# Mixer gate applied early, step-size products by pairs of channel blocks, gathered rows' operations dealt out over the last expert job

**Profiler page.** The page is one execution under the profiler, slowest core; times in us unless marked ns, Lnnn a source line. Parts: engine busy times, 40 slices in busy tenths (PEclk is TensorE's granted clock), DMA queues, the critical chain, the costliest instruction groups (busy, mean ns, idle before and its releaser), DMA issues.

```text
span 2134.7 us, 27513 instructions
## 1 busy us (share of the span) xinstructions
PE 2029.3 (95%) x10098; PEld 1639.8 (77%) x10098; DVE 1568.1 (73%) x1515; ACT 1104.0 (52%) x1131; POOL 87.3 (4%) x69
## 2 busy tenths in 40 slices
PE   5999899999999899989888999999999999999997
PEld 4766678888888778857747888888888888888885
DVE  3675576666663586769637888888888879788898
ACT  4463422222222433422216777776877777777774
POOL 0001000000000100025200000000000000000100
PEclk9999999999999999999998999999999999999998
DMA  9362354344532122412045999999999999999994
GB/s 342 117 237 85 114 184 172 130 158 144 178 137 79 60 79 80 150 67 80 31 177 212 377 348 379 343 380 375 352 376 352 373 347 379 346 379 377 355 393 163
DMA packets 238186, 501.95 MB, mean 235 GB/s; under 512 B 10584, under 2 KB 51976, under 8 KB 238120
## 3 DMA queue, kind: packets, MB, share of 16 engines
q1 hardware_dynamic: 231976, 490.46, 63.7%
q0 software_dynamic: 1904, 5.89, 0.7%
q10 hardware_dynamic: 4240, 4.70, 0.6%
HBM read 494.71 MB, written 6.31 MB: 235 GB/s over the span
## 4 chain that ended last, share of the span: by engine, by line
PE 61%; issue 25%; DVE 9%; ACT 2%; DMA 1%; POOL 1%; SPq 0%; ACTq 0%; DVEq 0%; POOLq 0%
PE PS L2419 13%; PE PS L2423 13%; PE PS L2422 13%; PE PS L2001 4%; PE PS L2003 4%; PE PS L2002 4%; PE PS L1941 3%; PE PS L2367 3%; DVE m_lo L1719 2%; PE PS L2095 1%; PE PS L2462 1%; DMA w_raw<-in_attn_w_qkv 1%; PE PS L2304 1%; PE PS L2345 1%; PE PS L1954 1%
## 5 line engine op out<-in xcount | busy, mean ns | idle before, releaser
L1719 DVE TENSOR_TENSOR m_lo<-m_raw,m_hi 128x2048 fp32r<-128x2048 f32 x336 | 752.1, 2287 | 141.7 <-ACT m_hi L1054 140.9
L1054 ACT ACTIVATE m_hi<-m_raw 128x2048 fp32r<-128x2048 f32 x336 | 622.5, 1908 | 70.6 <-DMA m_raw<-in_moe_w_gate 41.8
L2419 PE MATMUL PS<-m_hi,xe_hi 128*128 128x512 f32 x896 | 351.6, 392 | 9.9 <-DVE m_lo L1719 5.8
L2422 PE MATMUL PS<-m_lo,xe_hi 128*128 128x512 f32 x896 | 349.7, 390 | 0.0
L2423 PE MATMUL PS<-m_hi,xe_lo 128*128 128x512 f32 x896 | 349.7, 390 | 0.0
L2419 PEld LDWEIGHTS PS<-m_hi,xe_hi 128*128 128x128 f32 x896 | 168.7, 188 | 48.2 <-DVE m_lo L1719 9.4
L2423 PEld LDWEIGHTS PS<-m_hi,xe_lo 128*128 128x128 f32 x896 | 168.8, 188 | 35.4
L2422 PEld LDWEIGHTS PS<-m_lo,xe_hi 128*128 128x128 f32 x896 | 168.8, 188 | 34.5
L2419 PE MATMUL PS<-m_hi,hT_hi 128*128 128x512 f32 x448 | 180.2, 402 | 2.9 <-DVE hT_lo L1894 2.9
L2001 PE MATMUL PS<-a_hi,f_hi 128*128 128x512 f32 x448 | 175.4, 391 | 2.0 <-DVE a_lo L1403 2.0
L2423 PE MATMUL PS<-m_hi,hT_lo 128*128 128x512 f32 x448 | 175.5, 392 | 0.0
(11 more groups left out here) (342 smaller groups left out, 3155.5 us busy)
## 6 DMA issues: line engine op xcount, KB each, us to landing
m_raw<-in_moe_w_gate SPq DMA_DIRECT2D x112, 1024.0 KB, 5.3
m_raw<-in_moe_w_up SPq DMA_DIRECT2D x112, 1024.0 KB, 5.7
m_raw<-in_moe_w_down SPq DMA_DIRECT2D x112, 1024.0 KB, 5.3
slab<-in_w_mod SPq DMA_DIRECT2D x19, 2048.0 KB, 9.8
s_raw<-in_ssd_w_in SPq DMA_DIRECT2D x20, 1024.0 KB, 5.2
f_raw<-in_ffn_w_gate SPq DMA_DIRECT2D x14, 1024.0 KB, 4.9
f_raw<-in_ffn_w_up SPq DMA_DIRECT2D x14, 1024.0 KB, 5.1
f_raw<-in_ffn_w_down SPq DMA_DIRECT2D x14, 1024.0 KB, 4.9
```

The lines of the kernel that those rows point to most:

```text
L1054: nc.scalar.activation(m_hi[:, v % HS_, :], m_raw[:, v % RS, :], ACT.Copy).then_inc(moe_hi, 1)
L1719: nc.vector.tensor_tensor(m_lo[:, v % RS, :], m_raw[:, v % RS, :], m_hi[:, v % HS_, :].bitcast(F32), ALU.subtract)\
L2419: ins = nc.tensor.matmul(bank, hi, w_hi, start=start, stop=False)
L2422: nc.tensor.matmul(bank, hi, w_lo, start=False, stop=False)
```

**Old kernel.**

| | us |
|---|---|
| median of 3 runs | 2137.63 (2136.73 to 2139.88) |
| the profiled execution's own time | 2136.72 |
| its span in the profile | 2134.7 |
| TensorE (PE) busy | 2029.3 (95%) |
| VectorE (DVE) busy | 1568.1 (73%) |
| ScalarE (ACT) busy | 1104.0 (52%) |
| GpSimd (POOL) busy | 87.3 (4%) |
| mean granted TensorE clock | 0.978 |

**Computes.**

```python
# end of layer 0: the MLP's sum is gated by the modulation and added to the residual
f = _swiglu(tokens, ffn_w_gate[k], ffn_w_up[k], ffn_w_down[k])      # d_ff 3584
h_lat = h_lat + g2_l * f[:, f.shape[1] - n_lat:]
h_ctx = h_ctx + g2_c * f[:, :f.shape[1] - n_lat]
# start of layer 1: norm, modulation, projections; dt are 64 step sizes per token
a = _modulate(_rms_norm(h, norm1_g[i]), sh1, sc1)
z, xbc, dt = jnp.split(a @ w_in, [SSD_D_INNER, SSD_D_INNER + SSD_CONV_CH], axis=-1)
dt_f = jax.nn.softplus(dt[..., :SSD_N_HEADS] + dt_bias_f)
# experts: a token's output is the sum of two gated expert outputs
out = out + gates[..., e:e + 1] * _swiglu(x, w_gate[e], w_up[e], w_down[e])
h_lat = h_lat + g2_l * out
return _rms_norm(h_lat, final_g)
```

**Change tried.** Four edits. (1) In the last slice of the dense MLP, the sum of the first six slices is gated and added to `H` by GpSimd at the slice's start. The last slice's first down half is gated from PSUM into `facc` by VectorE and added to `H` by GpSimd; its second half is gated from PSUM into a temporary and added to `H` by VectorE, bank by bank. (2) The modulation columns of the next layer (`next_columns`) are read after the normed tokens instead of between the mean square and its root's reciprocal. (3) The step-size products go over pairs of channel blocks in the outer loop, and each pair signals; VectorE writes that pair's `a_lo` then. The first `rest_scan` comes after the modulated tokens instead of before them, and `dt_`'s bias is added after `a_lo`. (4) The gathered rows' operations of the last job come one tile at a time: gating after D 1 and D 3, adding after D 2 and D 4.

```diff
@@ -635,13 +637,16 @@
             pool.wait_ge(h_ready, T)
             pool.memset(facc, 0.0).then_inc(facc_zero, 1)
 
-            for i, t in enumerate(range(0, T, 2)):
-                pool.wait_ge(facc_done, i + 1)
+            pool.wait_ge(facc_done, 1)
+            for t in range(T):
                 pool.tensor_tensor(facc[:, t, :], facc[:, t, :], modb[:, 3 if t < CT else 2, :], ALU.mult).then_inc(facc_gated, 1)
-                pool.wait_ge(facc_gated, i + 1)
-
-                pool.wait_ge(h_ready, T + t)
-                pool.tensor_tensor(H[:, t, :], H[:, t, :], facc[:, t, :], ALU.add).then_inc(h_ready, 1)
+                pool.wait_ge(facc_gated, t + 1)
+                pool.tensor_tensor(H[:, t, :], H[:, t, :], facc[:, t, :], ALU.add).then_inc(facc_added, 1)
+
+            for t in range(T):
+                pool.wait_ge(facc_done, t + 2)
+                pool.wait_ge(facc_added, T + t)
+                pool.tensor_tensor(H[:, t, :], H[:, t, :], facc[:, t, :], ALU.add).then_inc(facc_added, 1)
 
             pool.wait_ge(v_full, v0["norm2"] + 4)
             pool.wait_ge(a_full, a0["norm2"] + 4)
@@ -1430,18 +1435,38 @@
                     f = facc[:, t, hf * N:hf * N + N]
                     nc.vector.tensor_tensor(f, f, v_bank(g), ALU.add).then_inc(v_free, 1)
 
+            def sums_done():
+                dve.wait_ge(v_free, v0["ffn"] + NFV * (FC - 1))
+                dve.sem_inc(facc_done, 1)
+
             def last_down():
 
-                for t in range(T):
-                    add_down(1, (2 * t, 2 * t + 1), FC - 1)
-                    dve.wait_ge(v_free, v0["ffn"] + NFV * (FC - 1) + 4 + 2 * T + 2 * t + 2)
-                    if t % 2 == 0:
+                for j in range(2 * T):
+                    t, hf = j // 2, j % 2
+                    g = v0["ffn"] + NFV * (FC - 1) + 4 + j
+                    dve.wait_ge(facc_added, t + 1)
+                    dve.wait_ge(v_full, g + 1)
+                    nc.vector.tensor_tensor(facc[:, t, hf * N:hf * N + N], v_bank(g - NFV * (FC - 1)),
+                                            modb[:, 3 if t < CT else 2, hf * N:hf * N + N], ALU.mult).then_inc(v_free, 1)
+                    if hf:
+                        dve.wait_ge(v_free, g + 1)
                         dve.sem_inc(facc_done, 1)
-                    else:
-                        step(nc.vector.tensor_tensor(facc[:, t, :], facc[:, t, :], modb[:, 3 if t < CT else 2, :], ALU.mult))
-
-                        dve.wait_ge(h_ready, T + t)
-                        nc.vector.tensor_tensor(H[:, t, :], H[:, t, :], facc[:, t, :], ALU.add).then_inc(h_ready, 1)
+                for j in range(2 * T):
+                    t, hf = j // 2, j % 2
+                    g = v0["ffn"] + NFV * (FC - 1) + 4 + 2 * T + j
+                    c_ = slice(hf * N, hf * N + N)
+                    dve.wait_ge(v_full, g + 1)
+                    if j >= 4:
+                        dve.wait_ge(down_gated, j - 3)
+                    nc.vector.tensor_tensor(mod_unit[:, j % 4, :], v_bank(g - NFV * (FC - 1)),
+                                            modb[:, 3 if t < CT else 2, c_], ALU.mult).then_inc(v_free, 1)
+                    dve.wait_ge(facc_added, T + t + 1)
+                    dve.wait_ge(v_free, g + 1)
+                    ins = nc.vector.tensor_tensor(H[:, t, c_], H[:, t, c_], mod_unit[:, j % 4, :], ALU.add)
+                    ins.then_inc(h_ready if hf else down_gated, 1)
+                    if hf:
+                        dve.wait_ge(h_ready, T + t + 1)
+                        dve.sem_inc(down_gated, 1)
 
             def mod_sum(second, k0, i):
 
...
@@ -1468,6 +1493,8 @@
                 rest_weights(3, ip, p)
                 if more:
                     mod_sum(0, 0, i)
+                else:
+                    sums_done()
                 hidden(0, i)
                 rest_hidden(0, i)
                 if more:
@@ -1486,11 +1513,9 @@
                 rest_hidden(3, i)
                 if more:
                     rest_weights(6, ip, p)
-                add_down(0, range(T), i)
-                if more:
+                    add_down(0, range(T), i)
                     rest_weights(7, ip, p)
-                add_down(0, range(T, 2 * T), i)
-                if more:
+                    add_down(0, range(T, 2 * T), i)
                     add_down(1, range(2 * T), i)
                     rest_weights(8, ip, p)
 
...
@@ -1523,19 +1548,20 @@
                 norm_gain(1, 1)
                 dve.sem_inc(modc_ready, 1)
 
-            norm_dve(2, before_root=next_columns, after_tokens=lambda: rest_scan(0))
+            norm_dve(2, after_tokens=next_columns)
 
 
 
             g = v0["dt"]
-            dve.wait_ge(v_full, g + 1)
+            rest_scan(0)
+            for q in range(4):
+                dve.wait_ge(ahi_ready, 4 + q + 1)
+
+                dve.wait_ge(*((dt_used, q + 1) if q < 3 else (v_full, g + 1)))
+                nc.vector.tensor_tensor(a_lo[:, 2 * q:2 * q + 2, :], aT[:, 2 * q:2 * q + 2, :],
+                                        a_hi[:, 2 * q:2 * q + 2, :].bitcast(F32), ALU.subtract).then_inc(alo_ready, 1)
             nc.vector.tensor_tensor(dt_[:, :, :], v_bank(g)[:, 0:T * 2 * SH].rearrange("p (t h) -> p t h", t=T),
                                     dtb_b[:, :].unsqueeze(1).to_broadcast([P, T, 2 * SH]), ALU.add).then_inc(v_free, 1)
-
-            for q in range(4):
-                dve.wait_ge(ahi_ready, 4 + q + 1)
-                nc.vector.tensor_tensor(a_lo[:, 2 * q:2 * q + 2, :], aT[:, 2 * q:2 * q + 2, :],
-                                        a_hi[:, 2 * q:2 * q + 2, :].bitcast(F32), ALU.subtract).then_inc(alo_ready, 1)
             rest_scan(1)
             rest_scan(2)
             dve.wait_ge(v_free, g + 1)
...
@@ -1853,20 +1879,20 @@
                 step(nc.vector.tensor_copy(rowi[:, :, :], rowf[:, 0, :, :]))
                 dve.sem_inc(rowi_ready, 1)
 
-            def gather_gated():
-
-                dve.wait_ge(y_fetched, 64)
-                for tt in range(LT):
-                    nc.vector.tensor_scalar(macc[:, tt, :], macc[:, tt, :], rowg[:, 0, tt:tt + 1], None, ALU.mult).then_inc(macc_ready, 1)
-                    dve.wait_ge(macc_ready, 2 * tt + 1)
-                    nc.vector.scalar_tensor_tensor(out=macc[:, tt, :], in0=y_back[:, tt, :], scalar=rowg[:, 1, tt:tt + 1],
-                                                   in1=macc[:, tt, :], op0=ALU.mult, op1=ALU.add).then_inc(macc_ready, 1)
-
-            def add_gathered():
-                for tt in range(LT):
-                    dve.wait_ge(macc_ready, 2 * tt + 2)
-                    step(nc.vector.tensor_tensor(macc[:, tt, :], macc[:, tt, :], modb[:, 2, :], ALU.mult))
-                    step(nc.vector.tensor_tensor(H[:, CT + tt, :], H[:, CT + tt, :], macc[:, tt, :], ALU.add))
+            def gather_gated(tt):
+
+                if tt == 0:
+                    dve.wait_ge(y_fetched, 64)
+                nc.vector.tensor_scalar(macc[:, tt, :], macc[:, tt, :], rowg[:, 0, tt:tt + 1], None, ALU.mult).then_inc(macc_ready, 1)
+                dve.wait_ge(macc_ready, 2 * tt + 1)
+                nc.vector.scalar_tensor_tensor(out=macc[:, tt, :], in0=y_back[:, tt, :], scalar=rowg[:, 1, tt:tt + 1],
+                                               in1=macc[:, tt, :], op0=ALU.mult, op1=ALU.add).then_inc(macc_ready, 1)
+
+            def add_gathered(tt):
+
+                dve.wait_ge(macc_ready, 2 * tt + 2)
+                step(nc.vector.tensor_tensor(macc[:, tt, :], macc[:, tt, :], modb[:, 2, :], ALU.mult))
+                step(nc.vector.tensor_tensor(H[:, CT + tt, :], H[:, CT + tt, :], macc[:, tt, :], ALU.add))
 
...
@@ -1893,10 +1919,10 @@
                         dve.wait_ge(th_ready, cc + 1 + FC * j)
                         nc.vector.tensor_tensor(hT_lo[:, cc % 3, :, :], mv_bank(it).rearrange("p (k s) -> p k s", k=4),
                                                 hT_hi[:, cc % 3, :, :].bitcast(F32), ALU.subtract).then_inc(mv_free, 1)
-                    elif it == ("D", 3) and not more:
-                        gather_gated()
-                    elif it == ("D", 4) and not more:
-                        add_gathered()
+                    elif kind == "D" and cc in (1, 3) and not more:
+                        gather_gated(cc // 2)
+                    elif kind == "D" and cc in (2, 4) and not more:
+                        add_gathered(cc // 2 - 1)
                     elif kind == "X" and cc == 1 and more:
                         rest_tokens(j + 1)
...
@@ -2210,9 +2236,12 @@
             pe.wait_ge(params_in, 16 * 9)
             g = v0["dt"]
             bank = open_v(g)
-            for t in range(T):
-                last = accumulate(bank[:, t * 2 * SH:(t + 1) * 2 * SH], [(aT[:, k, t * P:t * P + P], w_dt[:, k, :]) for k in range(KD)])
-            last.then_inc(v_full, 1)
+            for q in range(4):
+                for t in range(T):
+                    for k in (2 * q, 2 * q + 1):
```

(7 more changed lines are left out.)

**Outcome.** Change in run time: -0.5%.

The changed kernel takes 2126.70 us (median of 6 runs, 2126.16 to 2128.28) against 2137.41 us before (6 runs, 2135.42 to 2139.88): 10.7 us less, a ratio of 0.995 with a 95% interval of 0.9938 to 0.9963. The profiled execution took 2126.86 us, its span is 2124.9 us (before 2134.7).

The account below looks back on a forecast made before the run. The prediction took TensorE to bound the kernel almost everywhere, so only its standstills could shrink. Dense end 6.2, step-size products 2.2 and last job 2.5 us sum to 10.9 us, giving 2126.7 us, range 2123.5 to 2131.0.

Parts of the forecast that it names:

- Dense end: End of the dense MLP: residual done earlier and modulation columns moved, so the token transposes start about 6.2 us earlier.
- the residual: Dense MLP's end: early gating and bank-by-bank adds complete the residual at about 721.3 instead of 726.59, 5.3 us earlier.
- the columns: Modulation columns, read between the root and its reciprocal, move behind the token products: 0.9 us more.
- Step-size products by pairs: Start of the Mamba projections: a_lo hides behind the products, and a 0.6 us wait before the channel transposes goes: 2.2 us.
- Last expert job: Half of the gathered rows' gate and add stops delaying hT_lo and TensorE's 2.91 us wait: 2.5 us.
- Everything between is a serial sequence, so the gains should add: From dense end to last expert job: the three gains sum fully, 6.2 + 2.2 + 2.5 = 10.9 us.
- The slow side: Earlier gathered operations and GpSimd's eight early operations, which stretch VectorE's roundings, starve TensorE some 14 us: 2141 us.

**Why the prediction was right in total, and where its steps missed.**

The forecast was 10.9 us, 2126.7 us; measured were 10.7 us and 2126.7 us. The main cause is that TensorE stands still for less time, or not at all, at three seams of the program and runs less at the lower clock behind them: between the dense MLP and the step-size products (21.5 to 15.4 us, 6.0 us gained), between these and the Mamba projections (31.7 to 29.0 us from the first step-size product to the first channel transposes, 2.7 us), and ahead of the last down products of the last expert job (4.4 us). TensorE's busy time stayed at 2029 us. The account is read from one traced execution of each kernel. The agreement of the totals is partly luck: the last job gave 2 us more than forecast, and 2.2 us forecast by nobody were lost in the Mamba stage.

- **Dense end (forecast 6.2 us, measured 6.0 us).** The mechanism was right: the residual is complete 4.0 us behind the start of the last down product instead of 8.6 us. The parts were off. VectorE needs 1.5 us per bank, not 1.4, as the add starts 0.79 us behind its multiply; GpSimd's last add holds the first one back by 1.0 us (1.69 instead of 0.69 us), where 1.5 us were allowed. So the residual gave 4.6 instead of 5.3 us, and 0.9 us came from the columns, as forecast. The other 0.5 us, in nobody's sum, came from the clock: TensorE stood still for 2.75 instead of 7.77 us ahead of the token transposes, which then took 5.38 instead of 5.88 us. That the shorter wait is the reason isn't shown: behind one and the same 3.71 us wait they took 5.07 us with the dense end alone and 6.44 us in the same kernel with idle products further on.
- **Step-size products by pairs (forecast 2.2 us, measured 2.7 us at the mark).** The 1.74 us wait for `a_lo` and the 0.60 us wait ahead of the first channel transposes both went. The edit alone shows 2.6 us at the mark and yet 2137.21 us against 2137.27 us at the end.
- **Last expert job (forecast 2.5 us, measured 4.4 us).** The mechanism was right, but this step of the sum failed in its size: it took from the 2.91 us wait only the 2.5 us by which `hT_lo` would come earlier, and priced the products behind the wait as unchanged. Before, the first seven of them started 0.43 us apart instead of 0.23 us. With twelve idle products in the wait, and `hT_lo` as late as before, the 24 products took 5.3 instead of 6.9 us; 1.6 us of the gain are the clock. Dealt out alone, the gathered rows' operations brought 3.6 us, and 4.5 us in the trace between the first expert product and the rest of the last job's output.
- **"Everything between is a serial sequence, so the gains should add".** This step failed too. One edit at a time the kernel took 2133.65 us (gathered rows), 2136.45 us (dense end) and 2137.21 us (pairs) against 2137.27 us, together 4.5 us; the reading of the modulation columns was not moved alone, and the traces give it 0.9 us (a wait of 6.82 instead of 7.76 us ahead of the token transposes). Without one edit at a time the changed kernel took 2130.38 us (gathered rows), 2131.18 us (pairs) and 2131.37 us (dense end), which is 3.1 to 3.7, 3.9 to 4.5 and 4.0 to 4.7 us more than with all (the higher figures are against 2126.70 us, the lower ones allow for 0.6 us by which the kernel before was slower beside these runs). The gathered rows' edit adds to the rest. The dense end and the pairs don't, for two reasons that the traces show. First, with the early dense end the wait for `a_lo` is followed by seven products at the lower clock, which cost 0.9 us up to the first channel transposes, and the pairs remove that wait. Seven idle products in the wait went with full clock as well, but prove little: that execution had run longer at the lower clock just before (token transposes in 6.44 us), and three others that had done so (5.88 to 6.13 us) kept full clock behind the unfilled wait. What was followed by slow products is short transposes (5.07 and 5.38 us) with the wait; short ones without it (5.38 and 5.37 us) were not. Second, the Mamba stage loses 1.6 us with the dense end alone, mostly in a fall of the clock at the small sums of decays, 2.3 us with the pairs alone, and only 2.2 us, not 3.9, with both. With the pairs and a late dense end, a VectorE add in the scan is issued further ahead of the end of a GpSimd multiply and takes 4.0 instead of 2.7 us (seen in both kernels of this kind), 1.3 us of the 2.3; in the changed kernel it takes 2.7 us again. By the traces, from the last down product to VectorE's first rest of the last job's output, the three single edits give 6.9 us and the whole change 10.9 us. The medians leave a larger gap (4.5 of 10.7 us), mostly because the traced execution of the dense end alone was the fastest of its ten; what the slower ones lost is not known.
- **The slow side (2141 us: starved by the earlier gathered operations and by GpSimd).** VectorE did stay without idle time from 2050.8 us on, but TensorE had enough rounded halves ahead and shows no wait for them. GpSimd's eight operations in the last dense slice stretched three VectorE operations there (one `h_lo` from 0.69 to 1.91 us, two `f_lo` from 2.29 us each to 8.88 us together), all ahead of what TensorE needed.

What stays open: why the clock falls at the small sums of decays (about 1.5 us) in the changed kernel, and in three others with the early dense end, but not before, nor in the kernels with the late one, nor in the fifth with the early one, the dense end alone with the wait for `a_lo` filled. TensorE had been busy there throughout, last with 28 products of 32 columns. What goes with it, without being shown as its cause, lies 140 us ahead: in the four executions with the fall the token transposes took 5.07 to 5.38 us, in the six without it 5.82 to 6.44 us. Open too is where in the scan the pairs alone lose another 1 us.

**What to carry to other kernels.**

Price a wait of TensorE at the wait plus what the products behind it lose: here 2.9 us of standstill cost 4.5 us, and filling it with idle products returned 1.6 us with the wait itself untouched. That a wait is followed by lower clock isn't sure, though: behind one of 1.74 us it came in two traced executions and stayed away in three. An edit that shortens one wait can lose its worth further on, as the pairs alone did (2.6 us at the mark, 0.1 us at the end), so measure edits that touch neighbouring seams together and one left out at a time, not only singly. Beside GpSimd's adds and multiplies VectorE's operations of 128x512 from PSUM kept their 0.69 us here, while its adds between SBUF tiles took 1.69 to 3.99 us, until GpSimd's operation ended; so where GpSimd's work falls in time is part of the cost.

**What the runs showed of the hardware that was not expected.**

- After 2.91 us without work TensorE's granted clock was 0.61 and 0.54 of full in the next two stretches of 2 us, that is mostly its lower level, 1.2 GHz, before it was back at 2.4 GHz. The Trainium skill, "TensorE: Matmul & The Clock Gate", Part 1, says that a hardware monitor halves the array's clock according to how busy it has lately been; this trace agrees, with products 0.43 us apart against 0.23 us.
- The same code behind the same 3.71 us wait ran its 32 token transposes in 5.07 us in one execution and in 6.44 us in another. The same page says of the monitor's rhythm that "it doesn't reset when your kernel starts", so that the same kernel differs from run to run; these two numbers are in keeping with that. A change upstream moved falls of the clock to other places in code that it didn't touch: with the step-size products by pairs alone, the granted clock in the scan was 1.00 instead of 0.83 between 980 and 1000 us and 0.75 instead of 0.91 between 1040 and 1060 us.
- A VectorE add of 128x512 between SBUF tiles took 0.69 us alone, 1.69, 2.67 and 3.99 us beside a GpSimd operation, each time ending within about 0.6 us of that operation's end, while VectorE operations with a PSUM source kept 0.69 us. The Trainium skill, "SBUF — State Buffer", "SBUF: two separate sides", says that a VectorE operation with two SBUF inputs and a GpSimd operation that reads SBUF exclude each other for a whole instruction; these numbers agree.
